# Reordering the gate projections, the state-space kernel product and its output product among the attention steps of TensorE

## The edit

The ten gate and state-space fillers are laid out anew. `gate` 0 and 1, which stood ahead of the transposes `qkT` of q and k, become the fillers of rounds 0 and 1, and the other gates follow with one in each round to `gate` 6 in round 6. `k` leaves its place as the filler of round 1 and stands behind `pt` of round 0. `t_copy` 0 to 3 follow `pt` of rounds 1 to 4, one in each. `y` goes from round 5 to round 7, and `gate` 7 stands behind the last `pv`, ahead of the second half of the branch product. The job numbers follow the new order. ScalarE's wait for the last `v_copy` ahead of the first gate's copy is left out; `k` on TensorE still waits for the same count.

```diff
--- before.py
+++ after.py
@@ -188,12 +188,14 @@
 
 
         JOB_QKV = {(c, t): 2 * c + t for c in range(5) for t in range(TT)}
-        JOB_GATE, JOB_PV, n_job = {0: 10, 1: 11}, {}, 12
+        JOB_GATE, JOB_PV, n_job = {}, {}, 10
         for i in range(8):
-            if i not in (1, 5):
-                JOB_GATE[len(JOB_GATE)] = n_job
+            if i == 7:
+                JOB_PV[3] = n_job
                 n_job += 1
-            if i % 2:
+            JOB_GATE[i] = n_job
+            n_job += 1
+            if i % 2 and i < 7:
                 JOB_PV[i // 2] = n_job
                 n_job += 1
 
@@ -225,25 +227,16 @@
                 steps.append(("qk_std", 0))
             if j >= 5:
                 steps.append(("v_copy", j - 5))
-        steps += [("gate", 0), ("gate", 1), ("qkT", 0), ("qkT", 1)]
-        gates = 2
-        for i in range(8):
-            steps.append(("scores", i))
-            if i == 1:
+        steps += [("qkT", 0), ("qkT", 1)]
+        for i in range(7):
+            steps += [("scores", i), ("gate", i), ("pt", i)]
+            if i == 0:
                 steps.append(("k", 0))
-            elif i == 5:
-                steps.append(("y", 0))
-            else:
-                steps.append(("gate", gates))
-                gates += 1
-            steps.append(("pt", i))
-            if i in (2, 3, 4):
-                steps += [("t_copy", n) for n in ((0,), (1,), (2, 3))[i - 2]]
-            if i == 7:
-                steps.append(("branch", 0))
+            if 1 <= i < 5:
+                steps.append(("t_copy", i - 1))
             if i % 2:
                 steps.append(("pv", i // 2))
-        steps.append(("branch", 1))
+        steps += [("scores", 7), ("y", 0), ("pt", 7), ("branch", 0), ("pv", 3), ("gate", 7), ("branch", 1)]
 
 
         x1 = hT_flat.rearrange("p (t n) -> p t n", t=TT)
@@ -588,8 +581,6 @@
                 elif kind == "gate":
                     j = JOB_GATE[i]
                     act.wait_ge(S["proj_done"], j + 1)
-                    if i == 0:
-                        act.wait_ge(S["v_copied"], CH + 1)
                     copy(gT[:, 2 * i:2 * i + 2, :], banks[4 + j % 2][:, :]).then_inc(S["proj_copied"], 1)
                 elif kind == "scores":
                     act.wait_ge(S["pmax_ready"], i + 1)
```

## The computation

```python
h = _rmsnorm(x, norm1[l])
proj = h @ w_in[l]                       # q, k, v, u and the gates
gates = sigmoid(proj[..., o_g:])         # 2 x 1024 columns
q = _rope(_rmsnorm(q, q_norm[l])); k = _rope(_rmsnorm(k, k_norm[l]))
y_attn = _dilated_attention_mixer(q, k, v) @ w_attn_branch[l]
y_ssm = _s5_mixer(u, ...) @ w_ssm_branch[l]
mixed = gates[:, :, 0] * y_attn + gates[:, :, 1] * y_ssm
x = x + mixed @ w_out[l]
x = x + _moe(_rmsnorm(x, norm2[l]), ...) # 32 experts, top 4
```

## Baseline

| | |
|---|---|
| time, median of 3 runs (lowest to highest) | 1254.27 us (1252.98 to 1255.94) |
| profiled execution, its own time | 1252.98 us |
| its span | 1251.2 us |
| mean granted TensorE clock | 0.977 of full speed |
| busy: TensorE, VectorE, ScalarE | 1158.2, 425.5, 213.9 us |
| read from HBM, rate over the span | 442.68 MB, 355 GB/s |
| chain that ended last, by engine | PE 54%, DMA 36%, DVE 4% |

### Profiler output for the unedited kernel

One profiled execution on the slowest core, in us unless ns is written; L12 is line 12 of the kernel. 1 busy time (PEld: TensorE's weight loads), 2 busy tenths in 40 slices (PEclk: granted clock), 3 DMA queues, 4 the chain that ended last, 5 costly groups with the idle time before them and its releaser, 6 DMA issues.

```text
span 1251.2 us, 14783 instructions
## 1 busy us (share of the span) xinstructions
PE 1158.2 (93%) x5808; PEld 541.1 (43%) x5808; DVE 425.5 (34%) x810; ACT 213.9 (17%) x392; POOL 77.7 (6%) x86
## 2 busy tenths in 40 slices
PE   5599888999999999999899999989899999998997
PEld 4255776774444344334333333333343334333333
DVE  7668763435322223222222222222222222222222
ACT  3413434222111111111111011101111111010110
POOL 2764100002000000000000000000000000000000
PEclk9799998999999999999999999999999999999999
DMA  9954211558799999999999999999999999999994
GB/s 284 195 182 137 99 68 68 190 193 306 307 428 427 427 429 428 428 429 427 427 427 430 429 427 429 428 428 428 428 428 430 429 428 428 428 428 428 428 429 186
DMA packets 48049, 444.34 MB, mean 355 GB/s; under 512 B 7952, under 2 KB 9872, under 8 KB 23088
## 3 DMA queue, kind: packets, MB, share of 16 engines
q1 hardware_dynamic: 48016, 443.88, 86.7%
HBM read 442.68 MB, written 1.18 MB: 355 GB/s over the span
## 4 chain that ended last, share of the span: by engine, by line
PE 54%; DMA 36%; DVE 4%; SPq 3%; ACT 1%; issue 1%; DVEq 0%
PE bank L1401 22%; DMA ring<-w_gate_up 22%; DMA rest<-w_gate_up 12%; PE bank L1417 9%; PE bank L1255 4%; PE bank L1367 3%; PE bank L1374 3%; PE bank L1224 2%; PE bank L1300 2%; PE bank L1408 1%; DMA ring<-w_in 1%; PE bank L1294 1%; DVE ring L817 1%; PE bank L1211 1%; PE bank L1271 1%; PE bank L1245 1%
## 5 line engine op out<-in xcount | busy, mean ns | idle before, releaser
L1401 PE MATMUL bank<-ring,rest 128*64 128x512 f32 x1536 | 356.6, 604 | 16.6 <-DMA ring<-w_gate_up 16.1
L1401 PEld LDWEIGHTS bank<-ring,rest 128*64 128x64 f32 x1536 | 109.8, 139 | 238.8 <-issue 196.2
L505 ACT ACTIVATE rest<-bank 128x256 f32<-128x256 f32 (+3 forms) x198 | 94.4, 492 | 563.1 <-PE bank L1408 331.0
L1417 PE MATMUL bank<-ring,rest 128*64 128x512 f32 x768 | 175.4, 598 | 0.0
L1401 PE MATMUL bank<-rest 128*64 128x512 f32 x512 | 126.5, 605 | 18.3 <-DMA rest<-w_gate_up 18.3
L1036 DVE COPY rest<-bank 64x512 f32<-64x512 f32 x32 | 21.9, 683 | 318.3 <-PE bank L1417 318.3
L1011 DVE TENSOR_SCALAR rest<-bank 64x512 f32<-64x512 f32 x64 | 43.7, 683 | 177.1 <-PE bank L1401 177.1
L657 ACT ACTIVATE rest<-rest 64x512 f32<-64x512 f32 x64 | 40.0, 625 | 364.8 <-DVE rest L1011 364.8
L1367 PE MATMUL bank<-rest 128*128 128x128 f32 x544 | 94.2, 303 | 1.3 <-DVE rest L1001 1.3
L1367 PEld LDWEIGHTS bank<-rest 128*128 128x128 f32 x544 | 72.6, 195 | 44.8 <-issue 40.5
L1417 PEld LDWEIGHTS bank<-ring,rest 128*64 128x64 f32 x768 | 50.8, 136 | 88.8 <-issue 85.0
(11 more groups left out here) (251 smaller groups left out, 804.9 us busy)
## 6 DMA issues: line engine op xcount, KB each, us to landing
ring<-w_gate_up SPq DMA_DIRECT2D x96, 2048.0 KB, 25.5
ring<-w_down SPq DMA_DIRECT2D x48, 2048.0 KB, 28.7
rest<-w_gate_up SPq DMA_DIRECT2D x32, 2048.0 KB, 25.5
rest<-w_down SPq DMA_DIRECT2D x16, 2048.0 KB, 28.7
ring<-w_in SPq DMA_DIRECT2D x19, 1024.0 KB, 7.5
ring<-w_out SPq DMA_DIRECT2D x4, 1024.0 KB, 5.5
rest<-b_tr SPq DMA_DIRECT2D x4, 512.0 KB, 16.2
ring<-coef_rows SPq DMA_DIRECT2D x8, 256.0 KB, 10.7
```

Of the source, the lines that this page charges most:

```text
L505: copy = lambda o, i, **k: nc.scalar.activation(o, i, ACT.Copy, **k)
L1401: ins = mm(banks[4 + ch][CAP * half:CAP * half + CAP, :], here[:, kt, CAP * b:CAP * b + CAP], slot(q, kt)[:, D * half + 512 * ch:D * half ...
L1417: ins = mm(banks[7][CAP * half:CAP * half + CAP, :], acT[:, kt, :], w[:, 512 * half:512 * half + 512], start=kt == 0, stop=kt == KT - 1)
```

## Measured

New time over old: 1.0074, so slower.

| | before | after |
|---|---|---|
| time, median (lowest to highest), 4 runs each | 1254.78 us (1252.98 to 1255.94) | 1264.38 us (1262.71 to 1267.34) |
| ratio to before, 95% interval | | 1.0074 (1.0051 to 1.0096) |
| profiled execution, its own time and span | 1252.98, 1251.2 us | 1265.49, 1263.6 us |
| mean granted TensorE clock | 0.977 | 0.969 |

The account below looks back on a forecast made before the run. TensorE's path through the attention rounds was taken to bound the kernel: 14.3 + 1.5 - 8.2 = 7.6 us more, taken as 7 because a slow gate may not recur; forecast 1261.3 us, range 1257.3 to 1264.5.

Parts of the forecast that it names:

- the path: TensorE works almost without a gap from scores 1st at 147.55 us; everything behind the rounds, including the weight stream, follows it.
- The term for TensorE's clock: TensorE idle for most of 123 to 144 us; the low clock afterwards costs the rounds about 1.5 us.
- Two gate products: Gates 0 and 1 as fillers of rounds 0 and 1 add 2 x 7.17 = 14.3 us to TensorE.
- Nothing is won where the gates were: Ahead of the q and k transposes, VectorE still ends norms and rotations at 143.7 us; no gain.
- The row that the forecast went by: Profile row of gates 0 and 1 before: begun at clock 0.79 after a shorter gap, 15.69 us together.
- What is taken away: Waits and low clock removed at y, scores 1 and the transposes of round 1: together 8.2 us less.
- the wait of y for the copies of the short kernel: Ahead of product y, TensorE's wait for those copies goes: 3.62 us less.
- the low clock behind that wait: At y's start, full speed makes y take about 8.7 us instead of 11.7: 3.0 us less.
- two short waits: 1.05 us ahead of scores 1, now covered by k, and 0.57 us ahead of round 1's transposes go.
- the chance that it would not come back: One gate's slow run at a clock dip (8.9 us) may not recur, giving back up to 1.7 us.
- ScalarE's tanh behind gate 7: Gate 7's copy now precedes the tanh; that chain should end just as TensorE is ready for it.
- The strongest case for no slowdown: Weight stream alone sets the end, its prefetch absorbs the delay: time stays 1254 us; within 0.2% given 0.08.

## Afterwards

### Why the prediction was nearly right, and where it was short

The forecast was 7 us more (1261.3 us, 1257.3 to 1264.5); measured were 1264.38 us, 9.3 us more by the ratio. The direction and the path were right. The term for TensorE's clock was too small, and one loss, at the first expert, was not foreseen. That the time still lies within the range, by 0.1 us where the four runs spread over 4.6 us, is in part luck.

**The main cause.** Two gate products, 7.17 us each in the rounds of the trace, used to run while TensorE waited for VectorE's norms and rotations of q and k. The change puts them among the attention rounds, where TensorE has almost no time to spare: 14.3 us more. That is shown from both sides. With the gates and the short kernel moved, and y and the copies of the short kernel left in their rounds, the kernel took 1272.54 us against 1254.55, 18.2 more; with y alone moved late it took 1252.05, 2.8 less. In the trace of the former it is 12.4 us more from the transposes of round 0 to the first expert, where 14.3 less the two covered waits of 1.05 and 0.57 us make 12.7. The change is both moves together, and they do not simply add up: on the same chip the changed kernel took 10.3 us more than before (1.0082), so y's late place, with three of the four copies a round earlier, is worth 7.9 us beside the late gates (18.2 - 10.3), and y's late place alone 2.8 us. Alone it brings a wait of 1.46 us at the GLU product (the one behind y) and 2.1 us of slow transposes at the first expert; beside the late gates that wait is 0.26 us in either case, and the slow transposes are there with or without it. That is 3.3 of the 5.1 us by which the two worths differ; the rest is within the intervals.

**Nothing is won where the gates were.** The forecast said that VectorE ends its rotations no sooner, so that the emptied place gives nothing back. The traces agree: from the start of the last 64 matmuls of the projections to the second batch of transposes of q and k (sixteen of them, which wait for the copies behind VectorE's last rotation) it is 41.80 to 41.84 us in all seven traces, with the two gates in that place or not.

**The clock, sized at 1.5 us, cost 3.7 and 5.0 us in the two traces.** This is the term that was sized wrong. The forecast took the loss from gates 0 and 1 of before, which began at a granted clock of 0.79 after a short gap. But the emptied place is a longer idle: 11.34 us, eight transposes, 7.58 us, and the clock stood at 0.50 from 134 us until gate 0 was running. The second batch of transposes of q and k took 3.77 us instead of 2.55, scores 0 took 2.92 instead of 1.56, and gate 0 took 8.29 and 9.63 instead of 7.17. Together the stretch up to the transposes of round 0 grew from 11.74 us to 15.44 and 16.78. With gates 0 and 1 computed once more in the old place, results unused, the stretch was 11.74 us again and the kernel took 1259.80 us instead of 1265.57. So some 5.3 us of the changed kernel (by the ratios to before, 1.0040 and 1.0082, with 2.5 to 8.0 us by their intervals) are the clock's. The row that the forecast went by came after a gap of 2.6 us only, and stood for a gap seven times as long.

**What is taken away was sized well.** The forecast took off 8.2 us: the wait of y for the copies of the short kernel, the low clock behind that wait, and two short waits. y's wait of 3.62 us went; y took 8.9 us instead of 11.7, its first 32 matmuls 1.08 us instead of 1.94; the waits of 1.05 and 0.57 us are covered. From the transposes of round 0 to the first expert the two traces of the changed kernel are 4.2 and 5.9 us longer than before, where 14.3 less 8.2 makes 6.1. The difference between the two is one gate that ran 1.7 us slow at a clock dip, as one did in both traces of before, and in one of the changed kernel's; the forecast had taken off 0.6 us for the chance that it would not come back, which it did in one of the two.

**The last 1.5 us were not in the forecast at all.** In both traces of the changed kernel the first expert's transposes ran at a lower clock: it is 0.76 from 327 to 334 us, where the first trace of before has 1.00 from 315 to 321 us. From their start to the first product with weights it is 6.32 us against 4.79 and 4.80 before. All five traces of reordered kernels show it (6.3 to 6.9 us), with y alone moved too. Why the reordered kernels have this dip was not tried and stays open. It is also 2.1 of the 3.8 us by which the win of y alone, moved late, fell short (2.8 us, where its trace shows 6.6 up to the first expert); the other 1.7 us are as much as the slow gate, which that trace lacks, but whether its other executions had one is not known.

**ScalarE's tanh behind gate 7.** The forecast said that its chain ends just as TensorE is ready. The GLU product waited 0.26 us for the chain that runs from it over VectorE.

**The sum by the traces.** Up to the first product with expert weights the parts are 3.7 + 4.2 + 1.5 = 9.4 us in the first trace of the changed kernel and 5.0 + 5.9 + 1.5 = 12.4 us in the second. The runs give 9.3 us, and 10.3 us beside before on one chip; the second trace is of an execution of 1267.85 us, 2.3 us above the median of its kernel.

**The weight stream takes up nothing.** The strongest case for no slowdown was that the stream alone sets the end and absorbs the delay. It does not: from the first product with expert weights to the end it is 929.6 to 930.9 us in all seven traces (before and changed twice each, and the three other orders), though that product starts anywhere from 318.4 to 339.7 us. Nor does the late y hurt the first fills. SyncE's queue waits for y longer than before, 24.3 us against 17.7 (waits of the queue; us in total, times, longest; before first):

```profile
SPq L346 <- PE bank L1211: 17.7, 1, 17.7
SPq L339 <- PE bank L1202: 24.3, 1, 24.3
```

But from the start of the GLU product to the first expert it is 62.93 us in both traces (315.89 - 252.96 before, 327.72 - 264.79 after). With y alone moved late the queue waited 34.7 us for it, and the kernel was 2.8 us faster.

### What to carry to other kernels

Work that fills a place where an engine has to wait anyway is free there, and costs its full length once it is moved into a stretch where that engine has no gap; add up first what each place is worth. On TensorE the emptied place can cost a second time: here the work behind it started at half clock. Price this from the transposes and products that would then come first, and not from a row that began after a shorter gap: here the transposes took half as long again (3.77 us, not 2.55), the scores nearly twice as long (2.92, not 1.56), and the gate behind them still 1.1 to 2.5 us more. And where a late stage is bound by a stream that starts when the early stage ends, as in this kernel, a microsecond lost early is close to a microsecond at the end.

### What the runs showed of the hardware

Redundant matmuls in an idle stretch made the kernel faster: 64 matmuls more, and 1259.80 us instead of 1265.57. The half clock did not end with the idle: work began again at 148.21 us, and the stretch from 144 to 154 us still has 0.50 and the one from 154 to 162 us 0.76. Gate 0 of the changed kernel took 8.29 us in one execution and 9.63 in the other, so this loss scatters by over a microsecond. A lower clock also came in the midst of the rounds, where TensorE had gaps of only about 1 us: one gate took 8.86 us instead of 7.17 in both traces of before, in one of two of the changed kernel and in the one with y left in its round. It was the gate of the same round, the fourth, each time.
